# Other orders for the first loads, the squares and the router products, and sixteen small blocks of output weights

## Chip, cores and metric

The kernel runs as one program on the 8 cores of one Trainium2 chip. Each core works on 1024 of 8192 tokens, reads all the weights from HBM itself, and exchanges nothing with the others. The metric is the device time of the slowest core in microseconds (us).

## What is computed

The input x is 8192 tokens by 2048, float32. It is one layer and a last norm; all weights are float32 in HBM.

```python
h = rmsnorm(x, norm_mix_g)
proj = h @ w_in                           # 2048 x 4096: u, b, c, v of 1024 each
y_a = multiscale_pool(u, w_pool, pool_scale)   # trailing means over 2, 4, 8, 16 tokens, minus u, 4 groups of 256
y_b = short_gated_conv(b, c, v, conv_w)   # b * causal 3-tap conv of (c * v)
x = x + concat(y_a, y_b) @ w_out          # 2048 x 2048
h2 = rmsnorm(x, norm_ffn_g)
# router: softmax over 4 groups, top 1; softmax over the 8 experts of that group, top 2
x = x + sum over the two experts of weight * ((silu(h2 @ w_gate[e]) * (h2 @ w_up[e])) @ w_down[e])
out = rmsnorm(x, norm_final_g)
```

There are 32 experts of width 1024, each with three matrices of 2048 x 1024.

## The kernel before

The five engines each have a program of their own, in order, and wait on semaphores. Tokens lie along the free axis until the experts: x1 holds x transposed, 16 chunks of 128 channels by 1024 tokens (plus 16 tokens of halo in hT).

**Load and squares.** SP issues x in 8 pairs of chunks, then eight small constants. POOL issues w_in chunks 0 to 3 (512 KB in bf16, cast by the DMA from 1 MB) at once. For each of 16 rows k, DVE scales x1[k] by g1 into hT (dve_scale) and ACT squares it into a ring of four buffers (act_square). The squares are summed in two accumulators: even k on DVE (accA, dve_add_squares), odd k on POOL (accB, pool_add_squares, before any load of chunk 4). PE multiplies chunks 0 to 2 of w_in as rows come in (pe_first_chunks), then chunk 3, then sums the accumulators over partitions with f32 matmuls by a matrix of ones (pe_square_sums); ACT takes the root, DVE the reciprocal, and all that DVE does with the projection's results needs it.

**In-projection.** 32 chunks of w_in pass through four buffers; PE, ACT (copy out of PSUM) and DVE (pooling, convolution) work in a pipeline. POOL waits for PE to have read chunk n - 4, then issues chunk n, and beside 18 of them one cast from w_gate to the DRAM buffer early (convert_early, a quarter of a slab, 1 MB of float32 to 512 KB of bf16). Nine slabs are so converted early by 36 casts; the other 18 follow in the out-projection.

**Out-projection.** 32 jobs: job // 2 is the block of 128 output channels, job % 2 the half of the tokens; each is 16 matmuls of 128x512. w_out comes in 8 blocks of 256 columns (four jobs each, 1024 KB) through three buffers; the third buffer lies in the region that later belongs to ring slot 5, and so do acc2 and the pairs sq2 and h2u. For each job DVE adds the residual into x1 (L1117) and makes h2u, ACT squares x1, DVE adds the square to acc2, PE does one f32 router product of 36 columns (L554) and four transposes (L565) for the job before.

**Routing.** PE sums acc2 and the last two squares by columns, turns the logits; DVE's chain dve_route finds the groups and experts, and dve_select makes the selection matrix S.

**Experts.** Every expert has six weight slabs (gate, up, gate, up, down, down; 4 MB float32 in HBM, 2048 KB in bf16) that POOL issues in order into a ring of six slots: slab n waits until PE has read slab n - 6 (slab_read). All DMAs with a cast are on POOL's one queue. Slab 0 is loaded in the in-projection, slab 1 at its end, slab 2 behind it, slabs 3 and 4 (they lie over mixT) when the out-projection is done, slab 5 when the routing has let go of its region. Slab 6(k+1) comes from the early buffer. PE gathers tokens by S, does gate and up, combines the expert before (L629, with DVE L1226), then down (L709). At the start of expert 0 it also turns x1 back to tokens (L599).

## Time and profile before

| | us |
|---|---|
| three runs: lowest, median, highest | 2769.61, 2816.83, 2828.55 |
| profiled execution, time | 2773.32 |
| profiled execution, span of the slowest core | 2772.3 |
| spans of the 8 cores | 2756.3 to 2772.3 |
| PE busy | 2070.9 (75%) |
| DVE busy | 1107.3 (40%) |
| ACT busy, POOL busy | 305.2 (11%), 164.0 (6%) |

The span runs from the first to the last instruction of the slowest core, and the time has some 1 us around it. In the rows below, PE is the matmul engine, DVE the vector, ACT the scalar engine, POOL GpSimd, which here mainly issues DMAs. KB of a DMA is what lands in SBUF; a cast reads twice that. Landmarks: the load ends at about 46 us, the in-projection at 289 us, the out-projection at 441 us, the first gather of expert 0 starts at 458 us.

### The profile page before, as it was taken

Reading aid. Unit: us, or ns where it says so; the run is one execution under the profiler, and the core shown is the slowest. Engines: PE = TensorE matmul, PEld = TensorE weight load, DVE = VectorE, ACT = ScalarE, POOL = GpSimd, SP = SyncE. Lnnn points to the kernel's source line nnn. Section 1 sums busy time; section 2 is a strip of 40 time slices with the busy share of each in tenths; the row PEclk is TensorE's granted clock in tenths of the full one; section 3 lists DMA queues with packets and bytes.
Section 4 is the critical chain, followed back from the end, with each engine's and each line's share of the span. In section 5 each row is a group of like instructions: output and inputs, shape, how many; then the busy total and the mean of one; then the engine's idle time right before and its main releaser. Section 6 shows DMA issues by size and latency. Waiting matters only on the chain.

```text
span 2772.3 us, 32158 instructions; the slowest of 8 cores (2756.3 to 2772.3 us)
## 1 busy us (share of the span) xinstructions
PE 2070.9 (75%) x11806; PEld 977.8 (35%) x11806; DVE 1107.3 (40%) x1580; ACT 305.2 (11%) x545; POOL 164.0 (6%) x288
## 2 busy tenths in 40 slices
...
DMA  7999899999999999999999999999999999999995
GB/s 179 144 130 130 124 127 140 185 186 186 189 187 187 186 186 170 171 171 172 171 172 171 172 172 171 172 171 172 171 172 173 172 171 172 173 173 172 172 169 168
DMA packets 41685, 467.85 MB, mean 169 GB/s; under 512 B 6016, under 2 KB 8448, under 8 KB 13568
## 3 DMA queue, kind: packets, MB, share of 16 engines
...
## 4 chain that ended last, share of the span: by engine, by line
PE 61%; DVE 20%; issue 8%; another core or an unknown queue 7%; ACT 1%; DMA 1%; DVEq 1%; SPq 0%; ACTq 0%
PE pb L690 22%; DVE arena L1226 15%; PE pb L709 10%; PE pb L666 10%; PE pb L490 7%; PE pb L629 4%; PE pb L545 4%; DMA arena<-xt 1%; DVE arena L1235 1%; ACT arena L876 1%; PE pb L554 1%; PE pb L819 1%; DVE arena L1318 1%; PE pb L640 1%
## 5 line engine op out<-in xcount | busy, mean ns | idle before, releaser
L1226 DVE TENSOR_TENSOR arena<-pb,arena 128x512 f32<-128x512 f32 x992 | 647.8, 688 | 684.7 <-PE pb L629 644.9
L690 PE MATMUL pb<-arena 128*128 128x512 bf16 x2048 | 639.4, 482 | 90.6 <-DMA arena<-w_gate 74.4
L629 PE MATMUL pb<-arena 128*128 128x512 bf16 x992 | 412.5, 431 | 278.7 <-DVE arena L1226 276.2
L690 PEld LDWEIGHTS pb<-arena 128*128 128x128 bf16 x2048 | 241.7, 120 | 462.1 <-issue 344.3
L709 PE MATMUL pb<-arena 128*128 128x512 bf16 x1024 | 285.8, 442 | 122.4 <-DMA arena<-w_down 122.4
L1246 DVE TENSOR_SCALAR arena<-pb,arena 128x512 bf16<-128x512 f32 x124 | 93.1, 751 | 567.5 <-PE pb L709 567.5
L629 PEld LDWEIGHTS pb<-arena 128*128 128x128 bf16 x992 | 97.3, 98 | 577.2 <-issue 555.2
L666 PE MATMUL pb<-arena 128*128 128x128 bf16 x4096 | 281.2, 235 | 2.1 <-DVE arena L1235 2.1
L666 PEld LDWEIGHTS pb<-arena 128*128 128x128 bf16 x4096 | 273.4, 107 | 17.0 <-issue 2.2
L490 PE MATMUL pb<-arena 128*128 128x512 bf16 (+1 forms) x1280 | 211.7, 322 | 0.0
L709 PEld LDWEIGHTS pb<-arena 128*128 128x128 bf16 x1024 | 110.0, 111 | 273.2 <-issue 198.8
L935 ACT ACTIVATE arena<-pb,arena 128x512 f32<-128x512 f32 x64 | 40.5, 683 | 1000.3 <-PE pb L690 1000.3
L490 PEld LDWEIGHTS pb<-arena 128*128 128x128 bf16 x1280 | 99.8, 97 | 112.2 <-issue 3.5
L887 ACT CAST arena<-pb 128x512 bf16<-128x512 f32 x128 | 74.9, 585 | 578.0 <-PE pb L666 578.0
L545 PE MATMUL pb<-arena 128*128 128x512 bf16 x512 | 115.6, 379 | 0.9 <-ACT arena L869 0.9
L1318 DVE SCALAR_TENSOR_TENSOR arena<-pb,arena 128x512 bf16<-128x512 f32 x64 | 45.1, 746 | 133.0 <-PE pb L690 133.0
L640 PE MATMUL pb<-arena 128*128 128x128 bf16 x256 | 20.2, 224 | 95.4 <-DVE arena L1235 95.4
L876 ACT COPY arena<-pb 128x1024 bf16<-128x1024 bf16 x32 | 32.4, 1012 | 451.6 <-PE pb L640 451.6
L376 POOL DMA_DIRECT2D arena<-w_up x64 | 33.8, 529 | 795.2 <-PE pb L690 679.4
L376 POOL DMA_DIRECT2D arena<-w_down x63 | 33.3, 528 | 698.3 <-PE pb L709 665.8
L545 PEld LDWEIGHTS pb<-arena 128*128 128x128 bf16 x512 | 48.8, 98 | 54.6 <-issue 1.4
L376 POOL DMA_DIRECT2D arena<-w_gate x54 | 28.5, 528 | 620.9 <-PE pb L690 608.0
...
## 6 DMA issues: line engine op xcount, KB each, us to landing
arena<-w_up POOLq DMA_DIRECT2D x64, 2048.0 KB, 67.2
arena<-w_down POOLq DMA_DIRECT2D x63, 2048.0 KB, 66.9
arena<-w_gate POOLq DMA_DIRECT2D x54, 2048.0 KB, 67.4
...
arena<-early POOLq DMA_DIRECT2D x9, 2048.0 KB, 47.8
...
arena<-xt SPq DMA_DIRECT2D x8, 1024.0 KB, 30.3
arena<-w_out POOLq DMA_DIRECT2D x8, 1024.0 KB, 19.6
```

Source lines behind the costliest of these rows:

```text
L376: h.dma_start(out=t.ring[b], in_=slab_source(t, n)).then_inc(s.d_ring[b], 16)
L490: ins = h.matmul(t.bk[bank_of((pc, n))][:, 0:hi - lo], lhsT=w[:, kk, :], rhs=t.hT[:, kk, lo:hi], start=(kk == 0), stop=(kk == KD - 1))
L545: ins = h.matmul(t.bk[job % 3], lhsT=w[:, kk, dc % 2 * P:dc % 2 * P + P], rhs=t.mixT[:, kk, half * 512:half * 512 + 512], start=(kk == 0), ...
L629: h.matmul(t.bk[4 + job % 2], lhsT=t.ST[eb][:, i * P:(i + 1) * P], rhs=t.Yb[:, nb * 512:(nb + 1) * 512], start=True, stop=True).then_inc(s ...
L666: ins = h.matmul(t.bk[b][:, dk * P:(dk + 1) * P], lhsT=t.h2[:, i, c * P:(c + 1) * P], rhs=Se[:, i, :], start=(i == 0), stop=(i == NT - 1))
L690: ins = h.matmul(t.bk[b0 + nh], lhsT=t.XeT[:, kk, :], rhs=w[:, k8, nh * 512:(nh + 1) * 512], start=(kk == 0), stop=(kk == KD - 1))
L709: ins = h.matmul(t.bk[4 + job % 2], lhsT=t.hidT[:, c, :], rhs=w[:, c, nn * 512:(nn + 1) * 512], start=(c == 0), stop=(c == KH - 1))
L876: h.copy(out=t.ST[e % 2], in_=t.bkb[6]).then_inc(s.st, 1)
L887: h.copy(out=t.XeT[:, 4 * q:4 * q + 4, :], in_=t.bk[b].rearrange("p (k s) -> p k s", k=4)).then_inc(s.xe, 1)
L1226: h.tensor_tensor(out=x, in0=t.bk[4 + job % 2].rearrange("p (c d) -> p c d", c=4), in1=x, op=ALU.add).then_inc(s.xc, 1)
L1246: h.tensor_scalar(out=t.Yb[:, nb * 512:(nb + 1) * 512], in0=t.bk[4 + job % 2], scalar1=t.wslot[:, e, 0:1], scalar2=None, op0=ALU.mult).the ...
L1318: h.scalar_tensor_tensor(out=t.hid[:, nh * 512:(nh + 1) * 512], in0=t.bk[2 + nh], scalar=t.wslot[:, e, 1:2], in1=t.sg[nh], op0=ALU.mult, o ...
```

## The change

The fourth w_in load waits for x pair 5 (the sixth pair of chunks). POOL does no adds: DVE adds all squares in one accumulator acc, in another order, and PE sums it with one f32 matmul for each part. w_out comes in 16 blocks of 128 columns (512 KB, two jobs each), three buffers in the MISC region; blocks 0, 1, 2 are issued beside w_in chunks 28, 30 and 31, block p when the jobs of block p - 3 are done. Behind the last of the w_in chunks five casts are issued (CAST_AT_END); 13 casts, not 18, are left for the out-projection. sq2 and h2u have one buffer each. So the region of ring slot 5 is free in the out-projection, and slab 5 is loaded there in two halves, behind blocks 4 and 5; slab 2 goes behind block 3. The router products of two channel blocks are done together, four in a row, in every fourth job. Column sums are 8 matmuls on acc2 alone, which now gets all squares, and Abf is one comparison with top2, ahead of dlt and mask2. The host's layout of w_out is changed to match.

```diff
@@ -32,7 +32,8 @@
 PRE_SLAB = {6 * (k + 1): k for k in range(NPRE)}
 PRE_ROWS = 32
 CAST_BESIDE = (8, 9, 10, 11, 12, 13, 14, 16, 17, 18, 19, 20, 21, 22, 23, 24, 25, 27)
-CAST_BETWEEN = {3: 2, 4: 2, 5: 3, 6: 2, 7: 9}
+CAST_AT_END = 5
+CAST_BETWEEN = {6: 1, 7: 1, 8: 1, 9: 2, 10: 1, 11: 1, 12: 2, 13: 1, 14: 1, 15: 2}
 NWO = 3
 PRE_PIECES = NPRE * (P // PRE_ROWS)
 DMA_SCRATCH = 4096
...
@@ -209,8 +209,7 @@
     t.xh = a.take(KD * HALO, F32)
     t.hsq = a.take(KD * HALO, F32)
     t.sqk = [a.take(TOK, F32) for _ in range(NSQ)]
-    t.accA = a.take(TX, F32)
-    t.accB = a.take(TX, F32)
+    t.acc = a.take(TX, F32)
     a = Carver(arena, O_MIX, O_H)
     ring34 = [a.take(8192, BF16) for _ in range(2)]
 
...
@@ -246,17 +245,14 @@
     t.ones_f = t.rank.rearrange("p i e -> p (i e)")[:, 0:P]
 
     a = Carver(arena, O_MISC, O_ROUTE)
-    wout = [a.take(KD * 256, BF16) for _ in range(2)]
-    a = Carver(arena, O_ROUTE, ARENA_BYTES)
-    wout.append(a.take(KD * 256, BF16))
-    t.wout = [w.rearrange("p (k c) -> p k c", k=KD) for w in wout]
+    t.wout = [a.take(KD * P, BF16).rearrange("p (k c) -> p k c", k=KD) for _ in range(NWO)]
     t.acc2 = a.take(TOK, F32)
-    t.sq2 = [a.take(512, F32) for _ in range(2)]
-    t.h2u = [a.take(512, BF16) for _ in range(2)]
-
-
-    t.lg = a.take(NT * 36, F32).rearrange("p (i n) -> p i n", i=NT)
-    t.lgT = Carver(arena, O_ROUTE, ARENA_BYTES).take(512, F32)
+    t.sq2 = Carver(arena, O_ROUTE, ARENA_BYTES).take(512, F32)
+    t.h2u = Carver(arena, O_ROUTE + 18432, ARENA_BYTES).take(512, BF16)
+
+
+    t.lgT = Carver(arena, O_MISC, O_ROUTE).take(512, F32)
+    t.lg = Carver(arena, O_MISC + 4096, O_ROUTE).take(NT * 36, F32).rearrange("p (i n) -> p i n", i=NT)
     a = Carver(arena, O_MISC + 6144, O_MISC + 8192)
     (t.gmax, t.gsum, t.gw, t.top1, t.top2, t.dlt, t.ed, t.den, t.p1, t.wt1, t.wt2) = (a.take(NT, F32) for _ in range(11))
     t.gsh, t.gexp, t.gmask, t.pen = (a.take(NT * 4, F32).rearrange("p (i n) -> p i n", i=NT) for _ in range(4))
...
@@ -362,9 +358,14 @@
     h.dma_start(out=t.ring[0][:, cols], in_=slab_source(t, 0)[:, cols]).then_inc(s.d_ring[0], 16)
 
 
+def load_slab5_half(h, t, s, half):
+    cols = slice(4096 * half, 4096 * half + 4096)
+    h.dma_start(out=t.ring[5][:, cols], in_=slab_source(t, 5)[:, cols]).then_inc(s.d_ring[5], 16)
+
+
 def slab_full(n):
 
-    return 16 * (n // NRING + 1) + (48 if n % NRING == 0 else 0)
+    return 16 * (n // NRING + 1) + {0: 48, 5: 16}.get(n % NRING, 0)
 
 
 def load_slab(h, t, s, n):
...
@@ -394,21 +395,11 @@
         h.wait_ge(s.dp, 4 * e + 2 * (part - 4) + 2)
 
 
-def pool_add_squares(h, t, s, k):
-
-    h.wait_ge(s.sq, k + 1)
-    if k > 3:
-        h.wait_ge(s.accB, (k - 3) // 2)
-    h.tensor_tensor(out=t.accB[:, HALO:TX], in0=t.sqk[1] if k == 3 else t.accB[:, HALO:TX], in1=t.sqk[k % NSQ],
-                    op=ALU.add).then_inc(s.accB, 1)
-
-
 def pool_program(h, t, s):
     for n in range(NWIN):
+        if n == FIRST:
+            h.wait_ge(s.d_xk[5], 16)
         load_win(h, t, s, n)
-    h.memset(t.accB[:, 0:HALO], 0.0).then_inc(s.hsq, 1)
-    for k in range(3, KD, 2):
-        pool_add_squares(h, t, s, k)
 
     cast = 0
     for n in range(NWIN, 32):
...
@@ -429,28 +420,27 @@
 
             h.wait_ge(s.pm, 16)
             load_wout(h, t, s, 0)
-        if n == 30:
-            load_wout(h, t, s, 1)
+        if n >= 30:
+            load_wout(h, t, s, n - 29)
+    convert_early(h, t, s, cast, cast + CAST_AT_END)
+    cast += CAST_AT_END
 
     h.wait_ge(s.pj, PJ_ALL)
     load_slab(h, t, s, 1)
 
-    h.wait_ge(s.conv, 8)
-    load_wout(h, t, s, 2)
-    load_slab(h, t, s, 2)
-    for p in range(NWO, 8):
-        h.wait_ge(s.op, 4 * (p - NWO) + 4)
+    for p in range(NWO, KD):
+        h.wait_ge(s.op, 2 * (p - NWO) + 2)
         load_wout(h, t, s, p)
-        convert_early(h, t, s, cast, cast + CAST_BETWEEN[p])
-        cast += CAST_BETWEEN[p]
+        if p == 3:
+            load_slab(h, t, s, 2)
+        if p in (4, 5):
+            load_slab5_half(h, t, s, p - 4)
+        convert_early(h, t, s, cast, cast + CAST_BETWEEN.get(p, 0))
+        cast += CAST_BETWEEN.get(p, 0)
 
     h.wait_ge(s.op, 32)
     load_slab(h, t, s, 3)
     load_slab(h, t, s, 4)
-
-    h.wait_ge(s.cs, 1)
-    h.wait_ge(s.tf, 32)
-    load_slab(h, t, s, 5)
     for n in range(NRING, 6 * NE - 1):
         slab_read(h, s, n - NRING)
         load_slab(h, t, s, n)
...
@@ -512,15 +502,12 @@
 def pe_square_sums(h, t, s, part):
 
     b, off, lo, hi = SQUARE_PARTS[part]
-    h.wait_ge(s.accA, KD // 2 - 1)
-    h.wait_ge(s.accB, KD // 2 - 1)
-    h.wait_ge(s.hsq, 1)
+    h.wait_ge(s.acc, KD - 1)
     h.wait_ge(s.hTh, 3)
     h.wait_ge(s.fb, PJ_COUNT[("H", 1 if part == 0 else 2)])
     if part == 2:
         h.wait_ge(s.rs, 2)
-    h.matmul(t.bk[b][:, off:off + hi - lo], lhsT=t.ones_f, rhs=t.accA[:, lo:hi], start=True, stop=False)
-    h.matmul(t.bk[b][:, off:off + hi - lo], lhsT=t.ones_f, rhs=t.accB[:, lo:hi], start=False, stop=True).then_inc(s.ssq, 1)
+    h.matmul(t.bk[b][:, off:off + hi - lo], lhsT=t.ones_f, rhs=t.acc[:, lo:hi], start=True, stop=True).then_inc(s.ssq, 1)
 
 
 def pe_pooled(h, t, s, gi):
...
@@ -539,20 +526,19 @@
 def pe_out_part(h, t, job, lo, hi):
 
     dc, half = job // 2, job % 2
-    w = t.wout[dc // 2 % NWO]
+    w = t.wout[dc % NWO]
     ins = None
     for kk in range(lo, hi):
-        ins = h.matmul(t.bk[job % 3], lhsT=w[:, kk, dc % 2 * P:dc % 2 * P + P], rhs=t.mixT[:, kk, half * 512:half * 512 + 512],
+        ins = h.matmul(t.bk[job % 3], lhsT=w[:, kk, :], rhs=t.mixT[:, kk, half * 512:half * 512 + 512],
                        start=(kk == 0), stop=(kk == KD - 1))
     return ins
 
 
-def pe_logits(h, t, s, job):
-
-    dc, half = job // 2, job % 2
-    h.wait_ge(s.x1, job + 1)
-    h.matmul(t.bk[5][64 * half:64 * half + 36, :], lhsT=t.wr[:, dc, :], rhs=t.x1[:, dc, half * 512:half * 512 + 512],
-             start=(dc == 0), stop=(dc == KD - 1)).then_inc(s.lgp, 1)
+def pe_logits(h, t, s, dc, half):
+
+    h.wait_ge(s.x1, 2 * dc + half + 1)
+    return h.matmul(t.bk[5][64 * half:64 * half + 36, :], lhsT=t.wr[:, dc, :], rhs=t.x1[:, dc, half * 512:half * 512 + 512],
+                    start=(dc == 0), stop=(dc == KD - 1))
 
 
 def pe_turn_h2(h, t, s, job):
...
@@ -562,21 +548,17 @@
         h.wait_ge(s.h2, job - 1)
     ins = None
     for c in range(4):
-        ins = h.transpose(t.bkb[3 + job % 2][:, c * P:(c + 1) * P], t.h2u[job % 2][:, c * P:(c + 1) * P], t.ident_b)
+        ins = h.transpose(t.bkb[3 + job % 2][:, c * P:(c + 1) * P], t.h2u[:, c * P:(c + 1) * P], t.ident_b)
     ins.then_inc(s.tf, 1)
 
 
-def pe_column_sums(h, t, part):
-
+def pe_column_sums(h, t, s, half):
+
+    h.wait_ge(s.acc2, 29 + half)
     ins = None
-    if part == 0:
-        h.matmul(t.bk[2][:, 0:NT], lhsT=t.ones_f, rhs=t.zero, start=True, stop=False)
-        for i in range(NT):
-            h.matmul(t.bk[2][:, i:i + 1], lhsT=t.acc2[:, i * P:(i + 1) * P], rhs=t.ones_f[:, 0:1], start=False, stop=False)
-    for c in range(4):
-        ins = h.matmul(t.bk[2][:, 4 * part + c:4 * part + c + 1], lhsT=t.sq2[part][:, c * P:(c + 1) * P],
-                       rhs=t.ones_f[:, 0:1], start=False, stop=(part == 1 and c == 3))
-    return ins
+    for i in range(4 * half, 4 * half + 4):
+        ins = h.matmul(t.bk[2][:, i:i + 1], lhsT=t.acc2[:, i * P:(i + 1) * P], rhs=t.ones_f[:, 0:1], start=True, stop=True)
+    ins.then_inc(s.cs, 1)
 
 
 def pe_turn_logits(h, t, s, half):
...
@@ -756,21 +739,25 @@
     h.wait_ge(s.d_cb, 48)
     h.wait_ge(s.wrg, 1)
     for job in range(32):
-        h.wait_ge(s.d_wo[job // 4 % NWO], 16 * (job // 4 // NWO + 1))
+        h.wait_ge(s.d_wo[job // 2 % NWO], 16 * (job // 2 // NWO + 1))
         if job >= 3:
             h.wait_ge(s.x1, job - 2)
         pe_out_part(h, t, job, KD - 1 if job < 3 else 0, KD).then_inc(s.op, 1)
-        if job >= 1:
-            pe_logits(h, t, s, job - 1)
+        if job >= 4 and job % 4 == 0:
+            for dc in (job // 2 - 2, job // 2 - 1):
+                pe_logits(h, t, s, dc, 0)
+                pe_logits(h, t, s, dc, 1)
+        if job >= 1 and job < 31:
             pe_turn_h2(h, t, s, job - 1)
-    pe_logits(h, t, s, 31)
-    h.wait_ge(s.acc2, 28)
-    h.wait_ge(s.sq2, 31)
-    pe_column_sums(h, t, 0)
+    pe_logits(h, t, s, 14, 0)
+    pe_logits(h, t, s, 14, 1)
+    pe_logits(h, t, s, 15, 0).then_inc(s.lgp, 1)
+    pe_turn_h2(h, t, s, 30)
+    pe_logits(h, t, s, 15, 1).then_inc(s.lgp, 1)
+    pe_column_sums(h, t, s, 0)
     pe_turn_logits(h, t, s, 0)
-    h.wait_ge(s.sq2, 32)
-    pe_column_sums(h, t, 1).then_inc(s.cs, 1)
     pe_turn_logits(h, t, s, 1)
+    pe_column_sums(h, t, s, 1)
     pe_turn_h2(h, t, s, 31)
 
 
...
@@ -843,7 +830,7 @@
 def act_square(h, t, s, k):
     h.wait_ge(s.d_xk[k // 2], 16)
     if k >= NSQ:
-        h.wait_ge(s.accA if k % 2 == 0 else s.accB, max((k - k % 2 - 4) // 2, 1))
+        h.wait_ge(s.acc, max(k - NSQ, 1))
     h.activation(out=t.sqk[k % NSQ], in_=t.x1[:, k, :], func=AF.Square).then_inc(s.sq, 1)
 
 
...
@@ -1017,10 +1004,10 @@
 def dve_add_squares(h, t, s, k):
 
     h.wait_ge(s.sq, k + 1)
-    if k > 2:
-        h.wait_ge(s.accA, (k - 2) // 2)
-    h.tensor_tensor(out=t.accA[:, HALO:TX], in0=t.sqk[0] if k == 2 else t.accA[:, HALO:TX], in1=t.sqk[k % NSQ],
-                    op=ALU.add).then_inc(s.accA, 1)
+    if k > 1:
+        h.wait_ge(s.acc, k - 1)
+    h.tensor_tensor(out=t.acc[:, HALO:TX], in0=t.sqk[0] if k == 1 else t.acc[:, HALO:TX], in1=t.sqk[k % NSQ],
+                    op=ALU.add).then_inc(s.acc, 1)
 
 
 def dve_halo(h, t, s):
...
@@ -1115,10 +1102,16 @@
     h.wait_ge(s.op, job + 1)
     x = t.x1[:, dc, half * 512:half * 512 + 512]
     h.tensor_tensor(out=x, in0=t.bk[job % 3], in1=x, op=ALU.add).then_inc(s.x1, 1)
+
+
+def dve_h2(h, t, s, job):
+
+    dc, half = job // 2, job % 2
     h.wait_ge(s.x1, job + 1)
-    if job >= 2:
-        h.wait_ge(s.tf, job - 1)
-    h.tensor_scalar(out=t.h2u[job % 2], in0=x, scalar1=t.g2t[:, dc:dc + 1], scalar2=None, op0=ALU.mult).then_inc(s.h2u, 1)
+    if job >= 1:
+        h.wait_ge(s.tf, job)
+    h.tensor_scalar(out=t.h2u, in0=t.x1[:, dc, half * 512:half * 512 + 512], scalar1=t.g2t[:, dc:dc + 1],
+                    scalar2=None, op0=ALU.mult).then_inc(s.h2u, 1)
 
 
 def dve_square_sum(h, t, s, job):
...
@@ -1164,15 +1157,14 @@
     h.wait_ge(s.rt, 10)
     h.reduce_max(out=t.top2, in_=t.em2, axis=AX.X).then_inc(s.rt, 1)
     h.wait_ge(s.rt, 11)
+    h.tensor_tensor(out=t.Abf, in0=t.em, in1=wide(t.top2, NE), op=ALU.is_ge).then_inc(s.Abf, 1)
+
+    h.wait_ge(s.Abf, 1)
+    h.tensor_scalar(out=t.neg, in0=t.Abf, scalar1=-1.0, scalar2=FAR, op0=ALU.add, op1=ALU.mult).then_inc(s.rt, 1)
     h.tensor_tensor(out=t.dlt, in0=t.top2, in1=t.top1, op=ALU.subtract).then_inc(s.rt, 1)
     h.tensor_tensor(out=t.mask2, in0=t.em2, in1=wide(t.top2, NE), op=ALU.is_equal).then_inc(s.rt, 1)
-    h.wait_ge(s.rt, 13)
-    h.tensor_tensor(out=t.Abf, in0=t.mask1, in1=t.mask2, op=ALU.add).then_inc(s.Abf, 1)
-
-    h.wait_ge(s.Abf, 1)
-    h.tensor_scalar(out=t.neg, in0=t.Abf, scalar1=-1.0, scalar2=FAR, op0=ALU.add, op1=ALU.mult).then_inc(s.rt, 1)
     h.wait_ge(s.rk, 1)
-    h.wait_ge(s.rt, 14)
+    h.wait_ge(s.rt, 12)
     h.tensor_tensor(out=t.rank, in0=t.bk[5][:, 0:NT * NE].rearrange("p (i e) -> p i e", i=NT), in1=t.neg,
                     op=ALU.add).then_inc(s.rank, 1)
 
...
@@ -1266,14 +1258,15 @@
 def dve_program(h, t, s):
     h.memset(t.ones_f, 1.0).then_inc(s.one, 1)
     h.memset(t.ss, 1.0).then_inc(s.one, 1)
-    h.memset(t.zero, 0.0).then_inc(s.one, 1)
     h.wait_ge(s.d_g1, 16)
     dve_halo(h, t, s)
     for k in range(KD):
         dve_scale(h, t, s, k)
-        if k % 2 == 0 and k >= 4:
-            dve_add_squares(h, t, s, k - 2)
-    dve_add_squares(h, t, s, KD - 2)
+        if k % 2 == 1 and k >= 3:
+            for v in range(max(k - 3, 1), k - 1):
+                dve_add_squares(h, t, s, v)
+    for v in range(KD - 2, KD):
+        dve_add_squares(h, t, s, v)
 
     h.wait_ge(s.d_cf, 128)
     h.tensor_tensor(out=t.wr, in0=t.wr, in1=t.g2t.unsqueeze(2).to_broadcast([P, KD, 36]), op=ALU.mult).then_inc(s.wrg, 1)
...
@@ -1297,8 +1290,12 @@
 
     for job in range(32):
         dve_residual(h, t, s, job)
-        if 3 <= job <= 30:
+        if job < 31:
+            dve_h2(h, t, s, job)
+        if job >= 3:
             dve_square_sum(h, t, s, job - 1)
+    dve_square_sum(h, t, s, 31)
+    dve_h2(h, t, s, 31)
     dve_route(h, t, s)
     h.wait_ge(s.rank, 1)
     dve_select(h, t, s, 0)
```

## Rows read from the trace of the kernel before

**Rows 1.** The page's head and its 40 slices, DMA in tenths

```profile
span 2772.3 us, 32158 instructions; the slowest of 8 cores (2756.3 to 2772.3 us)
...
DMA  7999899999999999999999999999999999999995
```

**Rows 2.** The page's costliest groups: the down projection

```profile
L709 PE MATMUL pb<-arena 128*128 128x512 bf16 x1024 | 285.8, 442 | 122.4 <-DMA arena<-w_down 122.4
```

**Rows 3.** Windows: length, busy time (records) by engine, PEclk, DMA share, GB/s

```profile
40.00:50.00 10.00, 5.44 (x32) 2.14 (x31) 10.00 (x7) 4.01 (x4) 5.71 (x3) 1.00 0.63 194
...
50.00:60.00 10.00, 8.01 (x44) 3.40 (x44) 7.93 (x7) 5.19 (x10) 4.91 (x6) 1.00 0.00 1
...
270.00:280.00 10.00, 10.00 (x71) 4.85 (x70) 0.00 (x0) 1.83 (x4) 0.00 (x0) 1.00 0.02 4
...
400.00:410.00 10.00, 10.00 (x48) 3.92 (x47) 3.56 (x6) 2.23 (x4) 0.00 (x0) 1.00 0.99 110
...
1100.00:2660.00 1560.00, 1107.53 (x6218) 520.57 (x6219) 554.70 (x819) 119.55 (x189) 66.53 (x126) 0.81 1.01 172
```

**Rows 4.** Timeline of DVE, 32 to 58 us: start, duration, operation, idle before

```profile
32.83 1.08 DVE L1013 TENSOR_SCALAR arena<-arena 128x1024 bf16<-128x1024 f32 x1 [3.45 <-DMA arena<-xt]
...
38.41 3.37 DVE L1022 TENSOR_TENSOR arena<-arena 128x1024 f32<-128x1024 f32 x1
...
41.71 1.40 DVE L1013 TENSOR_SCALAR arena<-arena 128x1024 bf16<-128x1024 f32 x2
...
53.30 2.83 DVE L1013 TENSOR_SCALAR arena<-arena 128x1024 bf16<-128x1024 f32 x1
...
56.05 1.21 DVE L1022 TENSOR_TENSOR arena<-arena 128x1024 f32<-128x1024 f32 x1
...
57.19 0.74 DVE L1279 TENSOR_TENSOR arena<-arena 128x576 f32<-128x576 f32 x1
```

**Rows 5.** Timeline of POOL, one add of squares

```profile
38.17 2.53 POOL L402 TENSOR_TENSOR arena<-arena 128x1024 f32<-128x1024 f32 x1 [0.23 <-ACT arena L847]
```

**Rows 6.** Timeline of PE, 57 to 102 us

```profile
57.62 4.00 PE L490 MATMUL pb<-arena 128*128 128x512 bf16 x32
...
62.40 0.99 PE L523 MATMUL pb<-arena 128*128 128x496 f32 x2
...
63.23 0.99 PE L522 MATMUL pb<-arena 128*128 128x496 f32 x2
...
101.60 1.87 PE L534 MATMUL pb<-arena 128*128 128x512 bf16 x4 [8.12 <-DVE arena L1078]
```

**Rows 7.** Timeline of PE, the last jobs of the out-projection and behind

```profile
435.17 1.05 PE L554 MATMUL pb<-arena 128*36 128x512 f32 x2
...
436.15 0.40 PE L565 MATMUL pb<-arena 128*128 128x128 bf16 x4
...
436.39 3.62 PE L545 MATMUL pb<-arena 128*128 128x512 bf16 x16
...
442.47 1.93 PE L575 MATMUL pb<-arena 128*128 128x1 f32 x16
```

**Rows 8.** Timeline of POOL, three DMA issues

```profile
288.93 0.53 POOL L376 DMA_DIRECT2D arena<-w_up  x1 [27.63 <-PE pb L490]
...
326.27 0.56 POOL L351 DMA_DIRECT2D arena<-w_out  x1 [17.05 <-PE pb L545]
...
521.08 0.53 POOL L376 DMA_DIRECT2D arena<-w_down  x1 [23.69 <-PE pb L709]
```

**Rows 9.** DMA, windows at 288.93, 326.27, 521.08, 903.50: KB, us to landing

```profile
arena<-w_up POOLq DMA_DIRECT2D x1, 2048.0 KB, 16.6
...
arena<-w_out POOLq DMA_DIRECT2D x1, 1024.0 KB, 22.4
...
arena<-w_down POOLq DMA_DIRECT2D x1, 2048.0 KB, 19.7
...
arena<-w_down POOLq DMA_DIRECT2D x1, 2048.0 KB, 62.1
```

More of the change, by code:

```diff
@@ L197, in buffers @@
     t.rstd = a.take(32, F32)
-    t.zero = a.take(NT, F32)
     t.rsp = a.take(2 * NT, BF16).rearrange("p (n i) -> p n i", n=2)
@@ L732, in pe_program @@
             pe_pieces(h, t, s, FIRST - 1, ("H",))
-            h.wait_ge(s.one, 3)
+            h.wait_ge(s.one, 2)
             pe_square_sums(h, t, s, 0)
@@ L751, in pe_program @@
     h.wait_ge(s.d_wo[0], 16)
+    h.wait_ge(s.d_wo[1], 16)
     for job in range(3):
```

22 lines of the change are left out of this document (11 added, 11 removed).

## The prediction

> **What bounds the kernel now.** I read the page's slices first, then the groups, then the windows of DMA, and last the time from issue to landing of single weight transfers. The slices show the 16 DMA engines at nine tenths from the third slice to the end, with one dip in the fourth to fifth slice, while the engines never reach that [rows 1]. The group of the down projection, 1024 matmuls, was held 122.4 us by w_down transfers [rows 2]. In 1100 to 2660 us the DMA share is 1.01 at 172 GB/s [rows 3]. One weight slab is 2048 KB in SBUF, 2.10 MB, so it costs 2.10/0.172 = 12.2 us, and there are 192. So the last two thirds of the kernel are a stream of transfers, and its end moves only if the stream gets ahead: either an idle stretch of the DMA goes away, or the stream stops waiting for a slot of the ring. Two idle stretches stand in the windows: from 46 to 60 us (share 0.63, then 0.00) and 270 to 289 us (share 0.02, and the next slab is issued only at 288.93, after 27.63 us of idle POOL) [rows 3, 8]. How far the stream runs behind its issues is the second thing to see. The slab issued at 288.93 into an empty queue landed after 16.6 us: 12.2 of transfer and 4.4 of latency. Slab 10 (first w_down of expert 1), issued at 521.08, landed after 19.7 us, only 3.1 more than on an empty queue. A slab issued near 903.50 took 62.1 us [rows 8, 9]. So at 521 us the stream has nearly caught up with PE, and from there on it falls behind; what is gained at slab 10 is what is gained at the end.
>
> **The start: squares off POOL.** Before, eight adds of squares run on POOL and seven on DVE. An add on POOL took 2.53 us, and the DVE add beside it 3.37 us where the free one took 1.21 us (1.14 from start to start); the last scaling of x took 2.83 us where two together take 1.40 us [rows 4, 5]. That last scaling ends at 56.13 us, and PE's first chunks end 1.5 us later, at 57.62 us [rows 4, 6]. After the change DVE does 15 adds alone. From the landing of the fourth pair of x rows, 32.83 us, DVE has 2 scalings and 2 adds (to 36.5 us), then 8 scalings and 6 adds ahead of the end of the last scaling: 8 x 0.70 + 6 x 1.14 = 12.4, so 48.9 us, then 4 adds to 53.5 us. The last x has landed by about 46 us (share 0.63 of 40 to 50 us), so DVE and not the transfer decides. PE's chunk 3 then starts at 50.4 in place of 57.62 us, 7.2 us earlier, ends its piece (4.00 us less overlap) at 54.3, after the last add, and the sum over partitions is one f32 matmul of 0.83 us in place of two (62.40 to 63.23 us) [rows 6]. The start gain is 7.2 + 0.9 = 8.1 us. It reaches PE, because from the square sums a DVE chain runs without a break until PE, idle for 8.12 us, resumes at 101.60 us [rows 6]; this chain has the same operations after the change. The bounds are 1 us, if the accumulated adds run as slowly as the slowest here (3.37 us each for four of them), and 10 us, if DVE keeps up with the transfers. I take 8.1, nearest to the free durations, since nothing else is left on POOL. The fourth w_in load now waits for x pair 5: PE needs it at 50.4 us, it is a 512 KB load of about 3.1 us at 172 GB/s plus 4.4, issued near 40 us, so it is hidden by some 3 us; if that cover is gone, its lateness counts fully. The wait stands on POOL ahead of the loads of chunks 4 and up, which wait for PE's first chunks anyway.
>
> **The gap at 270 to 289 us.** Five casts into the early buffer move here, behind the last w_in and the third w_out block. At 110 GB/s a cast of 512 KB (0.52 MB) takes 4.8 us [rows 3], so five take 24 us. The queue went empty near 270 us; three half blocks in place of two whole ones leave it 3 us shorter, so with the casts it ends near 291 us in old time; slab 1, issued at 288.93 us, would begin at 293.3 us. The casts fill the gap and cost the slab nothing.
>
> **The out-projection, on PE.** One job is 16 matmuls of 3.54 (the row's 3.62 less its overlap with the next), an f32 router product 0.98 and a turn 0.24 us [rows 7]. Four router products in a row cost 0.83 to 0.98 us each (0.83 is the step between equal f32 matmuls of 496 columns, 0.86 for 512) [rows 6, 7]: 24 of 32 become at most 0.12 us cheaper, 0 to 2.9 us, and I take 2. The residual and h2 of DVE and the squares of ACT now have one buffer each; in 400 to 410 us, two jobs, DVE is busy for 3.56 and ACT for 2.23 us [rows 3], so even a wait that spans four router products (4 us) is made up before the end of the next job. Nothing is added for it; without that cover each late h2 would cost a DVE operation, some 0.5 us a job.
>
> **The out-projection, on the queue.** A w_out block feeds two jobs, not four, and with three buffers it is issued only four jobs (19 us) ahead. Its cost is half of a 1024 KB load, 3.05 us at 172 GB/s. In old time: slab 1 ends at 305.5, block 3 at 308.6, slab 2 at 320.8, block 4 at 323.9 us. The load issued at 326.27 us before landed after 22.4 us, 3.0 us later than such a sum puts it [rows 8, 9], so block 4 lands in 323.9 to 326.9 us. Job 8 needs it right after job 7: 326.27 us less three router products not yet done, 323.3 us. PE so waits 0 to 3.6 us, and I take 2. The two halves of slab 5 (12.2 us) and one cast stand ahead of blocks 5 to 7, each then just in time; later ones have 3 to 6 us to spare. The queue holds 12 x 3.05 + 12.2 + 13 x 4.8 = 111 us behind slab 2 and runs dry at 432 us; slabs 3 and 4 are issued at the end of the jobs, near 441 us before.
>
> The Trainium skill, DMA: Bandwidth & Descriptors, section Bandwidth, advises to batch transfers to at least 1 MiB, which speaks against blocks of half the size. Were a block as dear as a whole one, the sum would be that of the slower rival below; by the rows it is not.
>
> **Between the stages.** The 16 small f32 records of the column sums (1.93 us) and the product ahead of them go, two more router products come behind the last job (1.7 us), and two small DVE operations leave the way to the selection matrix: 1 us saved, bounds -1 and 2 [rows 7].
>
> **The experts.** PE's shift at the first expert is 8.1 + 2 - 2 + 1 = 9.1 us. Slab 5 is loaded already, so behind slabs 3 and 4 the queue waits for slot 0: about 3 us idle ahead of slab 6, and again some 8 us ahead of slab 10, whose slot PE frees at 521.08 - 9.1 us. So slab 10 starts on an empty queue and lands 16.6 us after its issue, not 19.7: 9.1 + 3.1 = 12 us earlier than before. The 24 us of casts moved into the gap and the earlier slab 5 buy only these 3 us; the rest comes back as idle DMA in these two places. From slab 10 the queue is never empty again, as each expert of 61 us of PE work asks for 67 to 73 us of transfers.
>
> **Sum.** The profiled execution took 2773.3 us with a span of 2772.3 us. 2773.3 - 12 = 2761 us. The three runs shown have 2769.6, 2816.8 and 2828.6 us; the profiled one is close to the lowest. On the median, 2816.8 us, the same 12 us (0.4%) give 2805 us; that is the number I put down, since the median is the time given for before.
>
> **Rivals.** (a) The start gain fails: DVE, alone with 15 adds, ends them near 57 us as before, or the fourth w_in load is late. Then only the f32 matmul, 1 us, and the other terms stay: 1 + 1 + 3 = 5 us, 2768 us (2812 on the median). For it: DVE is busy all the way. Against: the free durations of the adds [rows 4]. (b) Slower: the sixteen blocks starve PE. If a block costs as much as a whole 1024 KB load, 6.1 us, 13 blocks add 40 us to the queue; 13 us of it fit ahead of the end of the jobs, 27 us hold PE. 12 - 27 gives 15 us slower, 2788 us (2832). It decides from 1.9 us more per block on (13 x 1.9 = 25, of which 13 are covered and 12 are the gain). Against it: a 1024 KB load in this queue already costs no more per byte than a slab. (c) The moved casts pay in full: if slab 10 were not held by its slot, 8 + 24 = 32 us are won, 2741 us (2784). Against it: the 19.7 us landing, which leaves 3.1 us [rows 9].
>
> **Chances.** Forecast 0.64, (a) 0.22, (b) 0.08, (c) 0.06. A measurement of this kernel can tell about 2%, 55 us, from no change. None of these cases reaches it: within 2% 0.97, faster 0.02, slower 0.01. The forecast's own range is 2754 to 2768 us on the profiled execution, 2798 to 2812 us on the median. As executions of one and the same kernel lie 2% apart and I can't tell which a new median falls on, the range reaches from the first's lower end to the median base with almost no gain and some spread: 2752 to 2824 us.
>
> **What would show it.** DVE adds of 1.2 us each and no long one; the last scaling near 49 us and the restart of PE near 93.5 us; DMA share near 1 in 262 to 284 us; a short PE wait on w_out at job 8 and none or little later; idle DMA right before the out-projection's end and ahead of slabs 6 and 10, slab 10 landing 16 to 17 us after its issue; the stage past 1100 us unchanged at 172 GB/s. I am wrong if slab 10 isn't issued about 9 us earlier, or if the stream finds idle time behind it.

## The result and the profile after

| | before | changed |
|---|---|---|
| median of 20 runs, us | 2779.87 | 2760.61 |
| lowest, highest | 2759.64, 2832.96 | 2741.07, 2808.64 |
| profiled execution, spans of the 8 cores | 2756.3 to 2772.3 | 2727.2 to 2741.0 |
| the same, median core at three points: slab 10 issued | 520.9 | 506.1 |
| slab 10 landed | 539.5 | 521.5 |
| last slab issued | 2657.2 | 2628.4 |

The ratio is 0.9918, 95% interval 0.989 to 0.9947: some 23 us less (15 to 30). The changed kernel is faster by a little, within the 2% I had set. Two repeats on other chips gave 0.9946 (0.9924 to 0.9968) and 0.9948 (0.993 to 0.9966), 15 and 14 us less. Comparisons here leave out executions in which one die ran at a lower clock; before and changed kernel both have them, 9 and 8 of 20, at about 2% more, and they are why the median of the three runs that I had of before (2816.8 us) stood 37 us above that of twenty.

The page of the changed kernel, head, DMA tenths of the 40 slices, and the down projection. The 8 of [rows 1] in the fifth slice is gone, and an 8 stands now in the seventh and in the eighth; the waits on w_down are 111.6 us where [rows 2] has 122.4.

```profile
span 2741.0 us, 32128 instructions; the slowest of 8 cores (2727.2 to 2741.0 us)
...
DMA  8999998899999999999999999999999999999997
...
L691 PE MATMUL pb<-arena 128*128 128x512 bf16 x1024 | 280.0, 436 | 111.6 <-DMA arena<-w_down 111.6
```

Windows on the slowest core: length, busy time (records) of PE, PEld, DVE, ACT, POOL, granted clock, DMA share, GB/s. They answer to [rows 3].

```profile
40.00:50.00 10.00, 10.00 (x61) 4.65 (x59) 9.59 (x11) 5.79 (x9) 0.86 (x2) 1.00 0.64 139
50.00:60.00 10.00, 9.66 (x71) 4.75 (x70) 7.21 (x5) 3.95 (x11) 2.86 (x7) 1.00 0.89 120
270.00:280.00 10.00, 9.50 (x54) 4.27 (x52) 6.05 (x6) 1.66 (x4) 0.00 (x0) 1.00 0.95 110
420.00:430.00 10.00, 10.00 (x54) 4.81 (x53) 4.58 (x8) 3.48 (x6) 0.00 (x0) 1.00 0.46 69
500.00:510.00 10.00, 9.37 (x84) 6.89 (x82) 0.75 (x1) 2.67 (x4) 0.00 (x0) 0.62 0.18 39
1100.00:2610.00 1510.00, 1085.30 (x6001) 507.05 (x6000) 549.32 (x812) 115.22 (x182) 64.92 (x123) 0.80 1.01 172
```

The idle stretch after the x load is nearly gone (share 0.89 where it was 0.00), and so is the one at 270 us (0.95 for 0.02). In their place the DMA idles at 420 to 430 us (0.46) and at 500 to 510 us (0.18), ahead of slab 10. The long stage is as before, share 1.01 at 172 GB/s.

The timeline of DVE around the end of the squares, start, duration, operation; [rows 4] before.

```profile
45.15 1.41 DVE L1000 TENSOR_SCALAR arena<-arena 128x1024 bf16<-128x1024 f32 x2
46.47 5.20 DVE L1009 TENSOR_TENSOR arena<-arena 128x1024 f32<-128x1024 f32 x4
```

Two scalings in 1.41 and four adds in 5.20 us: no DVE operation is long now. The last scaling ends at 46.6 us (56.13 before), the last add at 51.7. In the kernel before, the operations that lost most beside POOL's adds were the scalings: two took 5.61 us beside two such adds, where two take 1.41 us now.

```profile
44.17 5.61 DVE L1013 TENSOR_SCALAR arena<-arena 128x1024 bf16<-128x1024 f32 x2
```

```profile
44.09 5.14 POOL L402 TENSOR_TENSOR arena<-arena 128x1024 f32<-128x1024 f32 x2 [3.38 <-ACT arena L847]
```

The timeline of PE: the start, four router products in a row and what stands around them, a wait on w_out at job 8, the column sums. The first three answer to [rows 6], the rest to [rows 7].

```profile
49.31 4.00 PE L480 MATMUL pb<-arena 128*128 128x512 bf16 x32
...
53.17 1.91 PE L510 MATMUL pb<-arena 128*128 128x496 f32 x4
...
92.45 1.86 PE L521 MATMUL pb<-arena 128*128 128x512 bf16 x4 [7.71 <-DVE arena L1065]
...
300.87 1.91 PE L540 MATMUL pb<-arena 128*36 128x512 f32 x8
302.72 0.40 PE L551 MATMUL pb<-arena 128*128 128x128 bf16 x4
302.95 3.62 PE L532 MATMUL pb<-arena 128*128 128x512 bf16 x16
...
320.11 5.14 PE L532 MATMUL pb<-arena 128*128 128x512 bf16 x16 [5.97 <-DMA arena<-w_out]
...
433.62 1.05 PE L560 MATMUL pb<-arena 128*128 128x1 f32 x8
```

PE is back at 92.45 us (101.60). Eight f32 records, four products, take 1.85 us from start to start of what follows, where one took 0.98. The single records, which the line merges, start in pairs: the first two at 300.870 and 300.877 us, the next two at 301.327 and 301.334 us, and so on. And PE waits 5.97 us for block 4. The groups of PE in the out-projection, of before and then of the changed kernel (busy us, mean ns of one, idle time and what ended it), show what became of that:

```profile
L545 PE MATMUL pb<-arena 128*128 128x512 bf16 x512 | 115.6, 379 | 0.9 <-ACT arena L869 0.9
L554 PE MATMUL pb<-arena 128*36 128x512 f32 x64 | 33.5, 606 | 0.7 <-DVE arena L1117 0.7
```

```profile
L532 PE MATMUL pb<-arena 128*128 128x512 bf16 x512 | 118.7, 386 | 13.6 <-DMA arena<-w_out 11.7 <-ACT arena L856 1.0 <-DVE arena L1104 0.9
L540 PE MATMUL pb<-arena 128*36 128x512 f32 x64 | 16.4, 599 | 0.0
```

The products went from 33.5 to 16.4 us busy; 11.7 us of waits on w_out came, and the matmuls after a wait run slower (3.1 us in all, clock 0.82 and 0.84 in the windows of 310 to 330 us).

Last, the DMA issues that answer to [rows 8, 9]: POOL issues slab 10 at 511.02 us on this core, and it lands after 16.9 us, 4.4 of latency and one slab, so on an empty queue; w_out block 6, issued at 314.76, takes 24.3 us.

```profile
314.76 0.74 POOL L347 DMA_DIRECT2D arena<-w_out  x1 [6.59 <-PE pb L532]
...
511.02 0.53 POOL L377 DMA_DIRECT2D arena<-w_down  x1 [26.39 <-PE pb L691]
```

```profile
arena<-w_out POOLq DMA_DIRECT2D x1, 512.0 KB, 24.3
...
arena<-w_down POOLq DMA_DIRECT2D x1, 2048.0 KB, 16.9
```

### The profile page after: what moved, and what is told of

The parts are those of the page before. It is cut to its first block, busy times and chain, and to the rows that moved or that the text cites. A ratio compares the mean times of both kernels' runs of the same rounds, so it can differ in the third digit from the quotient of the medians.

```text
span 2741.0 us, 32128 instructions; the slowest of 8 cores (2727.2 to 2741.0 us)
## 1 busy us (share of the span) xinstructions
PE 2049.7 (75%) x11782; PEld 976.5 (36%) x11782; DVE 1107.3 (40%) x1589; ACT 308.5 (11%) x545; POOL 151.7 (6%) x289
## 4 chain that ended last, share of the span: by engine, by line
PE 60%; DVE 20%; issue 8%; another core or an unknown queue 6%; DMA 3%; ACT 1%; DVEq 1%; ACTq 0%; POOL 0%; POOLq 0%
PE pb L672 23%; DVE arena L1218 15%; PE pb L691 10%; PE pb L648 10%; PE pb L480 7%; PE pb L611 4%; PE pb L532 3%; DMA arena<-w_out 2%; DVE arena L1227 1%; ACT arena L863 1%; PE pb L806 1%; DVE arena L1315 1%; PE pb L496 1%; DMA arena<-w_in 1%
## 5 line engine op out<-in xcount | busy, mean ns | idle before, releaser
L691 PE MATMUL pb<-arena 128*128 128x512 bf16 x1024 | 280.0, 436 | 111.6 <-DMA arena<-w_down 111.6
L532 PE MATMUL pb<-arena 128*128 128x512 bf16 x512 | 118.7, 386 | 13.6 <-DMA arena<-w_out 11.7
```

Source lines behind the costliest of these rows:

```text
L532: ins = h.matmul(t.bk[job % 3], lhsT=w[:, kk, :], rhs=t.mixT[:, kk, half * 512:half * 512 + 512], start=(kk == 0), stop=(kk == KD - 1))
L691: ins = h.matmul(t.bk[4 + job % 2], lhsT=t.hidT[:, c, :], rhs=w[:, c, nn * 512:(nn + 1) * 512], start=(c == 0), stop=(c == KH - 1))
```

## The experiments

A row below has, besides the ratio to before, the mean core span: in each execution compared the median of the spans of the 8 cores, averaged over the executions (standard error 0.3 to 1.1 us). It is given as the distance to that of before on the same chip (2749.8, 2769.5 and 2769.0 us), so a difference of two rows is uncertain by 1 to 2 us. Slab 10 is its landing in the one profiled execution, median of the 8 cores, as the distance to 539.5 us, that of before in its first profile. Before was profiled on only one of the three chips (538.9 us there, on the six cores that were not held up).

| kernel | ratio to before, 95% | core span, us | slab 10 lands, us | PE waits on w_out, median core |
|---|---|---|---|---|
| changed, first repeat | 0.9946 (0.9924 to 0.9968) | -17.0 | -18.1 | 8.1 |
| changed, second repeat | 0.9948 (0.993 to 0.9966) | -16.8 | -16.3 | 9.0 |
| start_only | 0.9961 (0.9943 to 0.9979) | -9.9 | -9.9 | 0 |
| start_casts | 0.9975 (0.996 to 0.9991) | -7.2 | -8.5 | 0 |
| products_single | 0.9971 (0.9943 to 0.9999) | -11.4 | -13.6 | 0 |
| products_same_rows | 0.9964 (0.9948 to 0.9979) | -12.9 | -13.6 | 3.0 |
| products_same_half | 0.9938 (0.9917 to 0.9959) | -16.6 | -17.0 | 8.4 |
| casts_back | 1.0019 (0.9979 to 1.006) | -2.7 | -8.0 | 9.0 |
| slab5_late | 0.9925 (0.9885 to 0.9965) | -21.7 | -20.5 | 4.9 |
| casts_in_gaps | 0.9921 (0.9895 to 0.9947) | -21.7 | -22.0 | 4.2 |
| slab5_block15 | 0.9925 (0.991 to 0.9939) | -23.0 | -22.6 | 5.8 |

**The changed kernel again.** No edit; twice, each time as the base of its neighbours.

> The changed kernel once more, on the chip and in the hour of the three runs beside it, as their base. Expected: 0.989 to 0.995 of before, 15 to 30 us less, as the 20 runs of each gave (0.9918). In the trace: four router products in a row in 1.84 us, PE waits of 8 to 12 us on w_out, PE back from its first DVE wait at 92.5 us.

> The changed kernel on the chip of the three beside it, as their base. Expected: median core span 15 to 19 us below that of before, as on the chip of its first repeat (17.0).

17.0 and 16.8 us less in core span, 0.9946 and 0.9948: the same size on two chips, at the low end of what the first ratio allows. The products take 1.85 us for four again; PE is back at 93.6 and 92.4 us (median core), and its waits on w_out are 6.5 to 9.6 and 7.8 to 11.6 us, in the first repeat partly below the 8 to 12 expected.

**The kernel before, profiled on one of these chips.**

> The kernel before, profiled on the chip of the runs beside it. Expected if the later stage differs between chips and not between kernels: slab 10 issued at 521 us on the median core as in the first profile, and the way from there to the last slab's issue shorter than the first profile's 2135 us, near 2120 us, as in the changed kernels. Rival: the way is 2135 us again, and the changed kernel gains some 14 us in the expert stage itself.

On the first six cores (the other two spanned 2812 us) slab 10 is issued at 518 to 521 us and the last slab at 2653 to 2664 us: a way of 2142 us in the median, not 2120. The expectation failed. The rival, a gain of 14 us of the changed kernel inside this stage, doesn't hold either: on the same chip products_same_half, which differs from the changed kernel only in the order of its products, needs 2137 us, 5 us less, and 3 of these 5 are the shorter landing of slab 10. What differs is the chip: the same kernel before has a mean core span of 2749.8 us on one and 2769.5 and 2769.0 us on two others. On the first of these, the changed kernel, products_single and start_only need 2119 to 2121 us for the way (medians), though casts_back needs 2135 us there. Between the two first profiles the last slab's issue moved 29 us, of which 15 us lie up to slab 10's issue. The other 14 us, where nothing was changed, didn't come back in the profiles of one chip and are not to be counted as the change's; what made them is open.

**The start alone,** on the kernel before:

```diff
     for n in range(NWIN):
+        if n == FIRST:
+            h.wait_ge(s.d_xk[5], 16)
         load_win(h, t, s, n)
-    h.memset(t.accB[:, 0:HALO], 0.0).then_inc(s.hsq, 1)
-    for k in range(3, KD, 2):
-        pool_add_squares(h, t, s, k)
```

with the one accumulator on DVE and the one f32 matmul per sum that go with it.

> The kernel before with the new start alone: fourth w_in load behind x pair 5, all squares added on DVE in one accumulator, one f32 matmul per square sum. Theory S: PE comes back from its first DVE wait at 92 to 93 us in place of 101.6, everything behind shifts with it, 8 to 10 us less than before (0.9965 to 0.9971). Rival A (the early gain is taken up by a stream that is bound anyway): 0 to 3 us less than before, with a longer DMA backlog at slab 10.

9.9 us less, slab 10 issued 9.0 us earlier (511.9 for 520.9 us) and landed 9.9 us earlier: theory S, though PE's return is 1 us later than it said. On core 0 PE comes back at 93.83 us (100.76 before on that core).

```profile
93.83 1.87 PE L520 MATMUL pb<-arena 128*128 128x512 bf16 x4 [8.26 <-DVE arena L1064]
```

**The start and the moved casts,** blocks and products as before:

```diff
-CAST_BETWEEN = {3: 2, 4: 2, 5: 3, 6: 2, 7: 9}
+CAST_AT_END = 5
+CAST_BETWEEN = {3: 2, 4: 2, 5: 3, 6: 2, 7: 4}
...
+    convert_early(h, t, s, cast, cast + CAST_AT_END)
+    cast += CAST_AT_END
     h.wait_ge(s.pj, PJ_ALL)
     load_slab(h, t, s, 1)
```

> The kernel before with the new start and with five casts moved from behind the last w_out block to the end of the in-projection; w_out in 8 blocks, products one by one, slab 5 late. My prediction's step (the moved casts buy only the 3 us by which slab 10 landed late): median core span 3 to 5 us below that with the start alone, which was 9.9 us below before, so 13 to 15 below. Rival F (casts pay nearly in full, as moving them back in the changed kernel cost 14 us): 20 to 30 us below before.

Neither: 7.2 us below before. That is 2.7 us more than the start alone, but the two ran on different chips, the standard error of this difference is 1.4 us and the intervals of the ratios overlap, so a loss isn't shown; a gain of 3 to 5 us, let alone 20, is not there. The windows of core 0, first of start_only, then of start_casts:

```profile
260.00:300.00 40.00, 38.09 (x202) 16.76 (x205) 14.27 (x17) 7.28 (x15) 2.88 (x6) 1.00 0.50 84
...
400.00:510.00 110.00, 90.64 (x638) 54.82 (x643) 44.81 (x86) 20.46 (x35) 3.75 (x7) 0.91 0.93 153
```

```profile
260.00:300.00 40.00, 38.34 (x206) 16.73 (x205) 13.59 (x17) 7.64 (x15) 3.12 (x6) 1.00 0.99 131
...
400.00:510.00 110.00, 91.35 (x648) 54.95 (x647) 44.82 (x86) 20.09 (x34) 3.74 (x7) 0.91 0.78 132
```

The share at 260 to 300 us rises from 0.50 to 0.99, and that of 400 to 510 us falls from 0.93 to 0.78: 20 us of idle DMA filled, 17 us opened. Slab 10 is issued at the same time (511.9 and 512.4 us on the median core), since PE frees its slot then. A filled gap is worth nothing while the next thing that counts waits for PE.

**The casts moved back,** in the changed kernel:

```diff
-CAST_AT_END = 5
-CAST_BETWEEN = {..., 14: 1, 15: 2}
+CAST_AT_END = 0
+CAST_BETWEEN = {..., 14: 1, 15: 7}
```

> The changed kernel with its five casts moved back from the end of the in-projection behind w_out block 15. The gap of the DMA from 262 to 280 us opens again. Theory Q: the queue has 24 us more to do from there to slab 10; its idle places take up some 17 us (5 near 425, 3 near 435, 9 ahead of slab 10), so slab 10 lands some 7 us later and the kernel is 5 to 10 us slower than the changed one. Rival N (slab 10 is held by its slot alone): same time as the changed one, within 3 us. Rival F: the casts moved pay in full, 20 to 24 us slower.

14.3 us slower than the changed kernel, between the theory's 5 to 10 and F. Slab 10 is issued nearly as before the edit (506.1 for 505.3 us) but lands after 24 to 27 us, 10 us later. The queue is the later of the two here: with slab 5 in the out-projection there is no room for 18 casts. So moving the casts paid here, beside the early slab 5, and not in start_casts, without it; the two kernels differ in the blocks and the products too, so that slab 5 alone decides this is argued, not shown. The span lost 4 us more than slab 10's landing did; why is open.

This run also prices what the casts cost slab 1. With five casts ahead of it, slab 1 lands 18.5 us after its issue (median core of the first repeat), here after 15.9 us (before: 15.8), and PE's first wait on w_out, at job 8, is 3.6 us there and 2.2 us here.

**The router products one by one,** in the changed kernel:

```diff
-        if job >= 4 and job % 4 == 0:
-            for dc in (job // 2 - 2, job // 2 - 1):
-                pe_logits(h, t, s, dc, 0)
-                pe_logits(h, t, s, dc, 1)
+        if 1 <= job < 31:
+            pe_logits(h, t, s, (job - 1) // 2, (job - 1) % 2)
...
-    pe_logits(h, t, s, 14, 0)
-    pe_logits(h, t, s, 14, 1)
```

> The changed kernel with one router product behind each job again, all else kept. Four in a row take 1.84 us in the changed kernel, one takes 0.98 us, so PE gets some 16 us more work in the 32 jobs. Theory Q (the queue holds the out-projection): the PE waits on w_out of 8 to 12 us go away in exchange, and the stage ends only 4 to 6 us later; the kernel is 4 to 8 us slower than the changed one. Rival P (the products are what the change gains beyond my forecast): the stage ends 16 us later, and the kernel is 14 to 18 us slower than the changed one.

5.6 us slower, slab 10 issued 5.2 us later, no wait on w_out on any core: theory Q. One product takes 0.98 us again:

```profile
300.18 1.05 PE L540 MATMUL pb<-arena 128*36 128x512 f32 x2
301.16 0.40 PE L551 MATMUL pb<-arena 128*128 128x128 bf16 x4
```

**Why four take 1.85 us.** Two edits: the order within the four, and the rows of PSUM they write.

```diff
-            for dc in (job // 2 - 2, job // 2 - 1):
-                pe_logits(h, t, s, dc, 0)
-                pe_logits(h, t, s, dc, 1)
+            for half in range(2):
+                for dc in (job // 2 - 2, job // 2 - 1):
+                    pe_logits(h, t, s, dc, half)
```

> The changed kernel with its four router products in another order: both channel blocks of one token half, then both of the other, so that neighbours write the same 36 rows of PSUM; before, neighbours wrote rows 0 to 35 and rows 64 to 99 in turn. Theory O (two products run side by side in different columns of the array): four in a row take 2.9 to 3.5 us in place of 1.84, since only the middle pair can overlap, PE's waits on w_out shrink by the same, and the kernel is 0 to 3 us slower. Rival R (being in a row saves the time, whatever the order): four take 1.84 us again.

```diff
-    return h.matmul(t.bk[5][64 * half:64 * half + 36, :], lhsT=t.wr[:, dc, :], ...
+    return h.matmul(t.bk[5 + 2 * half][0:36, :], lhsT=t.wr[:, dc, :], ...
```

with the copies and transposes of the logits after it.

> The changed kernel with the router products of both token halves written to the same 36 rows of PSUM, in two banks, where it has rows 0 to 35 and 64 to 99 of one bank. Theory C (a product of 36 columns uses a part of the array, and two at different places run side by side, also when two others of the same place lie between in the order): four in a row now take 3.5 to 3.9 us in place of 1.84, the waits on w_out shrink, and the kernel is 2 to 6 us slower. Rival R (rows don't matter, being in a row does): 1.84 us and the same time.

The order doesn't matter (first fence, 1.85 us, against my theory O as I had put it), the rows do (second fence, 3.56 us for four):

```profile
300.65 1.92 PE L540 MATMUL pb<-arena 128*36 128x512 f32 x8
302.50 0.40 PE L551 MATMUL pb<-arena 128*128 128x128 bf16 x4
```

```profile
300.35 3.62 PE L541 MATMUL pb<-arena 128*36 128x512 f32 x8
303.91 0.40 PE L552 MATMUL pb<-arena 128*128 128x128 bf16 x4
```

Theory C: two products of 36 columns that write different rows run side by side. The single records show it directly: in products_same_half, as in the changed kernel, they start in pairs 7 to 14 ns apart and 0.43 us after the last pair, in products_same_rows one by one, 0.43 us apart. Two things stay open. Why the order makes no difference the record doesn't say, and the last edit moves one half to another bank of PSUM as well, so rows and banks weren't changed apart. Without the pairs the kernel is 3.9 us slower than the changed one on the same chip.

**Slab 5 late:** the two halves behind slabs 3 and 4.

```diff
-        if p in (4, 5):
-            load_slab5_half(h, t, s, p - 4)
...
     load_slab(h, t, s, 4)
+    load_slab5_half(h, t, s, 0)
+    load_slab5_half(h, t, s, 1)
```

> The changed kernel with slab 5 issued behind slabs 3 and 4, and not in two halves beside w_out blocks 4 and 5. Theory Q: the queue is 12 us shorter in the out-projection, the waits on w_out (7 to 12 us) shrink to 0 to 3 us, slab 3 is issued 5 to 8 us earlier, and slab 5 fills idle places of the queue ahead of slabs 6 and 10: 0 to 6 us less than the changed kernel. Rival E (the early slab 5 is what keeps the stream ahead): 5 to 12 us slower than the changed one.

21.7 us below before. The changed kernel wasn't run on this chip, but stood 17.0 and 16.8 below on two others, and products_same_half, its equal in time, 16.6 on this one: some 5 us better, theory Q. PE waits once or twice, 4.1 to 5.9 us and not the 0 to 3 expected, nearly all of it at job 8, ahead of which slab 5 didn't stand; slab 10 lands 3.5 us earlier than in products_same_half though its queue has slab 5 to do. Core 0:

```profile
PE pb L532 <- DMA arena<-w_out: 5.2, 1, 5.2
```

**Casts in the new gap:** two casts out of the out-projection and behind slab 9.

```diff
-CAST_BETWEEN = {6: 1, 7: 1, 8: 1, 9: 2, 10: 1, 11: 1, 12: 2, 13: 1, 14: 1, 15: 2}
+CAST_BETWEEN = {6: 1, 7: 1, 8: 1, 9: 1, 10: 1, 11: 1, 12: 1, 13: 1, 14: 1, 15: 2}
...
+        if n == 10:
+            convert_early(h, t, s, cast, cast + 2)
+            cast += 2
         slab_read(h, s, n - NRING)
```

> The changed kernel with two of its 13 casts taken out of the out-projection and issued behind slab 9, in the 9 us in which the queue is idle ahead of slab 10. Theory Q: 10 us of transfer leave a stage in which PE waits for the queue and land where it is idle: PE waits on w_out fall by 3 to 8 us, and the kernel gains 4 to 9 us on the changed one. Rival L: slab 10 is late by what the casts take over the idle time, and nothing is gained (within 3 us).

21.7 us below before again, PE waits of 3.4 to 6.3 us in place of 6.5 to 11.7, and slab 10 still lands after 16 to 19 us: theory Q.

**Slab 5 behind block 15,** the casts spread over the blocks:

```diff
-CAST_BETWEEN = {6: 1, ..., 12: 2, 13: 1, 14: 1, 15: 2}
+CAST_BETWEEN = {4: 1, 5: 1, 6: 1, ..., 12: 1, 13: 1, 14: 1, 15: 1}
...
-        if p in (4, 5):
-            load_slab5_half(h, t, s, p - 4)
...
+        if p == 15:
+            load_slab5_half(h, t, s, 0)
+            load_slab5_half(h, t, s, 1)
     h.wait_ge(s.op, 32)
```

> The changed kernel with slab 5 behind w_out block 15 in place of blocks 4 and 5, and the casts spread with one behind blocks 4 and 5 as well. Theory Q: the waits on w_out shrink to 0 to 5 us as with the late slab 5, and the idle places of the queue near 320 and 415 us that the late slab 5 left (14 us) are filled: 3 to 8 us less than the late slab 5 gave, 24 to 30 us below before in median core span. Rival L: slab 10 is held by its slot again, and it equals the late slab 5 (21.7 us below before).

23.0 us below before and 6.2 below the changed kernel on the same chip (0.9925 to 0.9948): faster than both kernels, and the lowest distance in the table, but only 1.3 us from slab5_late and casts_in_gaps, which its error doesn't tell apart. It lies outside the 24 to 30 I had set for Q and fits L, which said 21.7; PE's waits, 3.4 to 6.4 us, are no shorter than those of slab5_late. Slab 10 lands after 13 to 17 us, so it is held by its slot again, and the next step would have to shorten PE's way to it.

## Why the prediction was right or wrong

**The number.** I put down 2805 us, the measured median is 2760.6 us. It lies in the range, but the step "On the median, 2816.8 us, the same 12 us (0.4%) give 2805 us" failed: that median came from three runs, and twenty have 2779.9. Against that median my 2805 is a step up of 25 us, and the kernel went down. The sum itself, 2761 us on the profiled execution, is beside the changed kernel's median, but that is luck: the 2761 stood for one execution, and the changed kernel's own profile took 2742.35 us.

**The size.** I forecast 12 us less. Core spans give 17 us in two repeats, the first ratio 23 (15 to 30). The first ratio and the repeats overlap; what more than the change is in the first isn't settled.

**What bounds the kernel: right.** "What is gained at slab 10 is what is gained at the end" holds within 1.3 us in nine of the eleven rows of the table; products_single is 2.2 us off and casts_back 5.3 us.

**The start: right in size.** 8.1 us forecast, 9.9 measured alone in core span and 9.0 at slab 10's issue. DVE ended its last scaling at 46.6 and not 48.9 us, as the fourth pair of x rows was there by 29.99 us and not at 32.83; that this is due to the fourth w_in load's later issue is likely, but no run changes it alone. The 0.9 us of the f32 matmul is there, and so is PE's restart, 92.5 for 93.5 us. Rival (a) is out. POOL's adds had been the cause of the long operations: without them all adds take 1.2 to 1.3 us. I named the adds of DVE, but the scalings lost more: by the lines above one pair alone lost 4.2 us, a slow add 2.2 us (3.37 for 1.21). The Trainium skill, SBUF — State Buffer, section Who interferes with whom, says that a VectorE instruction with two SBUF inputs contends with a GpSimd one that reads SBUF. The trace agrees for the add: 3.37 us beside POOL's add of 2.53, 1.27 without.

**The casts: they filled the gap, but neither their cost nor their worth was as I said.** "The casts fill the gap and cost the slab nothing" failed: on the profiled core slab 1 lands after 20.0 us for 16.6, 3.4 us late, and casts_back takes the delay away again. That they "buy only these 3 us" was too much for them alone: in start_casts they bought nothing. It was right that the idle time comes back ahead of slab 10 (0.18 at 500 to 510 us).

**The router products: the step that was mis-sized.** "24 of 32 become at most 0.12 us cheaper, 0 to 2.9 us, and I take 2": over all 32 products the term measured 17 us (33.5 to 16.4 us busy), since I took the price of a row of f32 matmuls from two of 128 columns, and not of 36. The hint stood in the product's own row [rows 7], 128*36, and in the code, which writes rows 0 to 35 and 64 to 99 in turn. The Trainium skill, TensorE: Matmul & The Clock Gate, section Part 3: Packing small matmuls — row/col tiling, says that matmuls with few output columns run concurrently when each lands at another column place of the array. The trace agrees, 1.85 us for four at two places and 3.56 us at one; by that rule I would have forecast it.

**The waits on w_out: right place, mis-sized, and linked to the terms above.** I had 0 to 3.6 us and took 2, with "none or little later"; it was 6.5 to 11.7 us on every core, in 2 to 5 waits, the first at job 8 as said. That first one is about half of it (medians of 3.6 to 4.3 us in three profiles), and 2.2 us in casts_back: there slab 1 isn't late. All waits are gone in products_single, where PE has 16 us more work, and those behind job 8 nearly all in slab5_late: PE came sooner than I thought and the queue didn't. Of 17 us saved, the stage shows 4.6 (core 0: first to last residual 140.6 before, 136.0 us after). Most of the rest is waiting (7.8 us on that core) and slower matmuls. products_single confirms the exchange: 16 us more work cost 5.6.

Rival (b) had the place, PE held by the blocks, and not the cause. A block lands 3.5 to 3.7 us behind the transfer ahead of it (medians of three profiles), a 1024 KB load of before 7.2 us: half the size cost half the time, and not the 6.1 us a block that (b) needed. PE is held, for 8 to 9 us and not 27, because it is faster and the queue holds slab 5 and the late slab 1.

**Between the stages: mis-sized.** 1 us forecast, 3.1 measured (core 0: last residual to first gather 17.8, then 14.7 us): the last four products again, and 8 small matmuls for 17. Which of the two gave how much wasn't run apart.

**The sum redone for the median core** of the first two profiles: PE is 8.6 us ahead at the first residual, 4.2 more at the last and 3.5 more at the first gather of expert 0, together 16.3. It loses 1.5 us up to slab 10's issue, so 14.8 (520.9 to 506.1) against my 9.1. With a landing shorter by 3.2 us slab 10 is 18.0 us earlier, and the repeats are 17 us shorter at the end. My 3 us for the landing was right. The forecast fell short by the products' side-by-side run and what was left of it after the waits; had the waits been as I put them, it would have been further off.
